# Mixture-of-experts block: gathers and scatter-adds of a fixed 128 slots, or of a size picked by the expert's count

## The chip, the cores and the metric

The kernel runs on one core of one Trainium2 chip. Times are device microseconds of one execution, lower is better. The kernel was timed three times before the change; the profile is of one of these executions.

## The reference, cut to what matters

One layer of a streaming encoder: 512 tokens of width 1024 pass a mixing sub-layer (an mLSTM group and a sparse attention group) and then a mixture-of-experts sub-layer. The change lies in the second one. 64 experts of width 256 are routed with 8 experts per token, so an expert sees 64 tokens on average:

```python
scores = jax.nn.sigmoid(hf @ w_router)          # (512, 64)
...                                             # 4 of 8 groups, then top 8 experts
gw = gw / jnp.sum(gw, axis=-1, keepdims=True) * ROUTE_SCALE
...
def body(y, args):
    tok_b, g_b, e_b = args
    xb = hf[tok_b]                              # gather the expert's tokens
    u = jax.nn.silu(xb @ w_gate[e_b]) * (xb @ w_up[e_b])
    yb = (u @ w_down[e_b]) * g_b[:, None]
    return y.at[tok_b].add(yb), None            # scatter-add
...
shared = (jax.nn.silu(hf @ ws_gate) * (hf @ ws_up)) @ ws_down
```

## The kernel before

Four stages run one after the other: input projections, attention, routing (`stage_route`) and experts (`stage_experts`). The names of the engines: TensorE (PE) multiplies, VectorE (DVE) and ScalarE (ACT) work elementwise, GpSimd (POOL) issues the indirect DMAs, SyncE (SP) the loads of weights.

Routing computes on VectorE for each token and expert a rank: `posm` holds the token's place among the expert's tokens, or -1. It also counts the tokens of each expert (`n_e`, L1420) to find experts with more than 128 tokens, whose further tiles go to a loop of extra tiles; a table `extra_tab` holds them.

The expert stage goes through the 64 experts in turns of eight (`turns`): a hardware loop of seven turns, and an eighth written out. Every engine runs its own `step` for an expert:

- VectorE builds `pick`, a 0/1 matrix that compares each slot's rank with the tokens' places (L1869). Before the change the slots' ranks come from a table `K_RANK`, loaded in the routing stage (L1215), which deals the ranks over the 128 slots: slot s has rank `16 * turn + (s >> 3)`, where `turn` runs over eight values. With 64 tokens, half of each run of eight slots is filled.
- TensorE multiplies `pick` with `token_and_gate` (L2005), which gives for each slot its token and gate; VectorE turns that into `row_numbers` (L1587). A slot without a token gets a row number of 512 or more.
- GpSimd gathers the rows of the expert four ahead into one of four buffers `xg` (L1591), always with 128 slots. `bounds_check` makes the DMA skip row numbers over 511. It then adds the results of the current expert to `y_rows` in DRAM (L1597), with 128 slots and the same check. Ahead of a gather it waits for the row numbers and for the buffer; ahead of a scatter for both halves of `yb` (L1839 of ScalarE, L1942 of VectorE) and for the scatter before it.
- TensorE transposes the gathered rows (L2012); ScalarE and VectorE split them and the weights into a high and a low part (L1798, L1893, L1790, L1889); TensorE multiplies three pairs of them (L2022), then transposes `u` (L2030) and multiplies by the down weights (L2077).
- ScalarE and VectorE write `yb`, two slots in turn, after the scatter that last used the slot has landed.
- SyncE loads 3 MB of weights per expert into a ring of four.

The four first gathers are issued ahead of the loop. The last two experts are not scattered: a matmul places them (L2122) and VectorE adds the sums that SyncE reads back (L1728, L1986).

The core of GpSimd's step before:

```python
if ahead(AHEAD):
    pool.wait_ge(s_idx, e + AHEAD + 1)
    pool.wait_ge(s_xp, e + 1)
    pool.sem_inc(s_passed, 1)
    gather_rows(pool, n % RING, (n + AHEAD) % UNROLL).then_inc(s_g[n % RING], 16)
if ahead(2):
    pool.wait_ge(s_ya, e + 2)
    pool.wait_ge(s_yd, e + 2)
    pool.wait_ge(s_sc, SC0 + 16 * e)
    pool.sem_inc(s_passed, 1)
    add_rows(pool, n % 2, n).then_inc(s_sc, 16)
```

Of the kernel before, what the change touches and what calls it, by code (L numbers as in the profile page):

```python
# [47 lines left out]
STEPS = (SEQ - 1) // CAP  # L48

# [35 lines left out]
K_RANK = K_SEL  # L85


def constants():

    k = np.zeros((P, K_W + P), np.float32)  # L90
# [19 lines left out]
    slot = np.arange(P)  # L110
    turn = 4 * ((slot >> 2 ^ slot >> 5) & 1) + (slot & 3)
    k[:, K_W:K_W + P] = 16 * turn + (slot >> 3)
# [28 lines left out]
def stage_in(nc, A, G):  # L141
# [4 lines left out]
    with ExitStack() as own:  # L146
# [150 lines left out]
        def _(act):  # L297
            step = Chain(act, ach)

            act.dma_start(k[:, :], A["consts"][:, 0:K_W]).then_inc(s_in, 16)  # L300
# [813 lines left out]
def stage_route(nc, A, G):  # L1114

    with ExitStack() as own:  # L1116
# [82 lines left out]
        def _(sp):  # L1199
# [15 lines left out]
            sp.dma_start(k[:, K_RANK:K_RANK + P], A["consts"][:, K_W:K_W + P]).then_inc(s_in, 16)  # L1215
# [81 lines left out]
        def _(dve):  # L1297
# [66 lines left out]
            dve.wait_ge(s_in, 48)  # L1364
# [55 lines left out]
            step(nc.vector.tensor_copy(n_e, ps[:, 7, NT * E_N:(NT + 1) * E_N]))  # L1420
            step(nc.vector.tensor_scalar(k_e, n_e, float(CAP), None, ALU.is_gt))
# [28 lines left out]
        def _(pe):  # L1450
# [48 lines left out]
            pe.wait_ge(s_in, 48)  # L1499
# [37 lines left out]
def stage_experts(nc, A, G):  # L1537

    with ExitStack() as own:
# [49 lines left out]
        def gather_rows(pool, slot, n):  # L1589

            return pool.indirect_dma_start(out=xg[slot], out_offset=None, in_=G.h2_rows,  # L1591
                                           in_offset=bass.IndirectOffsetOnAxis(ap=sidx[:, n:n + 1], axis=0),
                                           bounds_check=SEQ - 1, oob_is_err=False)

        def add_rows(pool, slot, n):

            return pool.indirect_dma_start(out=G.y_sums, out_offset=bass.IndirectOffsetOnAxis(ap=sidx[:, n:n + 1], axis=0),  # L1597
                                           in_=yb[:, slot, :], in_offset=None, compute_op=ALU.add,
                                           bounds_check=SEQ - 1, oob_is_err=False)
# [4 lines left out]
        with ExitStack() as inner:  # L1604
# [130 lines left out]
            def _(pool):  # L1735
# [12 lines left out]

                def step(t, n, ahead):
                    e = UNROLL * t + n  # L1750
                    if ahead(AHEAD):
                        pool.wait_ge(s_idx, e + AHEAD + 1)
                        pool.wait_ge(s_xp, e + 1)
                        pool.sem_inc(s_passed, 1)
                        gather_rows(pool, n % RING, (n + AHEAD) % UNROLL).then_inc(s_g[n % RING], 16)
                    if ahead(2):
                        pool.wait_ge(s_ya, e + 2)
                        pool.wait_ge(s_yd, e + 2)
                        pool.wait_ge(s_sc, SC0 + 16 * e)
                        pool.sem_inc(s_passed, 1)  # L1760
                        add_rows(pool, n % 2, n).then_inc(s_sc, 16)
# [100 lines left out]
            def _(dve):  # L1862
# [4 lines left out]
                def build_pick(e, slot):  # L1867
                    for i in range(NT):
                        ins = nc.vector.tensor_scalar(pick[:, slot, i, :], k[:, K_RANK:K_RANK + CAP],  # L1869
                                                      posm[:, bass.ds(NT * e + i, 1)], None, ALU.is_equal)  # L1870
                    ins.then_inc(s_pick, 1)
# [84 lines left out]
                def extra(j):  # L1956
                    e = expert_of(dve, j)
                    dve.wait_ge(x_added, j + 1)
                    for i in range(NT):
                        ins = nc.vector.tensor_scalar(pick[:, 0, i, :], k[:, K_RANK:K_RANK + CAP], G.extra_base[:, bass.ds(j, 1)],  # L1960
                                                      posm[:, bass.ds(NT * e + i, 1)], ALU.add, ALU.is_equal)
# [169 lines left out]
def build(nc, A, out):  # L2131
    with ExitStack() as ctx:
        def sb(name, shape, dt=F32):
            return ctx.enter_context(nc.sbuf_tensor(name, shape, dt))
# [17 lines left out]
        G.extra_base = sb("extra_base", [P, P])  # L2152
        G.extra_tab = sb("extra_tab", [1, P + 1], I32)
# [50 lines left out]
```

## Time and profile before

| what | value |
|---|---|
| median of 3 runs | 1099.28 us (1097.76 to 1099.4) |
| profiled execution | 1097.76 us |
| its span, first to last instruction | 1095.8 us |
| TensorE busy | 1025.9 us (94%) |
| VectorE busy | 836.6 us (76%) |
| ScalarE busy | 524.7 us (48%) |
| GpSimd busy | 185.4 us (17%) |
| granted TensorE clock, mean | 0.976 |
| experts, from the first pass of the loop to its end | about 430 to 1070 us of the span |

The busy times are of the whole span. What bounds a stage is read from its own windows and waits. GpSimd's busy time in the expert stage is the writing of descriptors for its DMAs; a row's landing is a time of its own.

### The profile page before, as it was taken

How to read it: one execution, taken by the hardware profiler on the slowest of the kernel's cores; microseconds unless marked ns; L12 is line 12 of the kernel's file. 1: busy time of each engine (PE TensorE's matmuls, PEld its weight loads, DVE VectorE, ACT ScalarE, POOL GpSimd, SP SyncE). 2: the span in 40 equal slices, each digit the busy share in tenths (PEclk: the TensorE clock that was granted, in tenths of full speed). 3: DMA queues.
4: the chain of work that ended last, by engine and by line, in shares of the span. 5: the costliest groups of instructions: out<-in, count | busy, mean ns of one | idle time of the engine just before them, and what ended most of it. 6: DMA issues, size and time to landing. Idle time of an engine off the chain costs nothing.

```text
span 1095.8 us, 15133 instructions
## 1 busy us (share of the span) xinstructions
PE 1025.9 (94%) x4777; PEld 730.0 (67%) x4778; DVE 836.6 (76%) x1479; ACT 524.7 (48%) x610; POOL 185.4 (17%) x144
## 2 busy tenths in 40 slices
PE   0899998879998989999999999999999999999995
PEld 0798888657446546667667667667667767767762
DVE  4886899887574756878878878888888788787765
ACT  3425464264122035555555555555555555555532
POOL 0000000100000031222222222222232222222210
PEclk9899999899997999999999999999999999999998
DMA  9775210330786347999999999999999999999833
GB/s 356 256 272 192 82 38 1 132 120 1 266 323 264 121 131 262 341 370 356 355 377 359 344 354 357 359 360 356 356 358 345 356 362 364 365 369 361 289 62 120
DMA packets 89189, 296.24 MB, mean 270 GB/s; under 512 B 17169, under 2 KB 29629, under 8 KB 79677
## 3 DMA queue, kind: packets, MB, share of 16 engines
q1 hardware_dynamic: 69332, 259.18, 63.0%
q0 software_dynamic: 18304, 33.60, 12.5%
q10 hardware_dynamic: 1514, 2.97, 0.7%
q8 instruction: 21, 0.34, 0.1%
q14 instruction: 18, 0.15, 0.0%
HBM read 289.39 MB, written 39.32 MB: 300 GB/s over the span
## 4 chain that ended last, share of the span: by engine, by line
PE 61%; DVE 2%; DMA 1%; issue 0%; ACT 0%; POOLq 0%; DVEq 0%
PE ps L2022 32%; PE ps L2077 20%; PE ps L2012 6%; PE ps L2030 1%; PE ps L2122 1%; DMA xg<-h_rows,row_numbers 1%; PE ps L2005 1%; DVE main L1996 0%; DVE main L1986 0%; PE ps L2040 0%; DVE pick L1869 0%; DVE xt L1997 0%; DVE w_gate_up_lo L1889 0%; DVE xT_lo L1893 0%; ACT xT_hi L1798 0%
## 5 line engine op out<-in xcount | busy, mean ns | idle before, releaser
L1889 DVE TENSOR_TENSOR w_gate_up_lo<-side,w_gate_up_hi 128x2048 fp32r<-128x2048 f32 x64 | 146.7, 2292 | 63.4 <-ACT w_gate_up_hi L1790 63.4
L1889 DVE TENSOR_TENSOR w_gate_up_lo<-main,w_gate_up_hi 128x2048 fp32r<-128x2048 f32 x64 | 146.7, 2292 | 63.4 <-ACT w_gate_up_hi L1790 63.4
L1790 ACT ACTIVATE w_gate_up_hi<-main 128x2048 fp32r<-128x2048 f32 x64 | 122.2, 1910 | 72.1 <-PE ps L2022 72.1
L1790 ACT ACTIVATE w_gate_up_hi<-side 128x2048 fp32r<-128x2048 f32 x64 | 122.1, 1909 | 70.2 <-PE ps L2022 68.9
L1597 POOL DMA_INDIRECT y_rows<-yb,row_numbers x62 | 102.8, 1657 | 304.1 <-issue 193.5
L2022 PE MATMUL ps<-w_gate_up_hi,xT_hi 128*128 128x512 f32 x512 | 144.2, 403 | 0.8 <-DVE xT_lo L1893 0.8
L2022 PE MATMUL ps<-w_gate_up_hi,xT_lo 128*128 128x512 f32 x512 | 137.5, 390 | 0.0
L2022 PE MATMUL ps<-w_gate_up_lo,xT_hi 128*128 128x512 f32 x512 | 137.4, 390 | 0.0
L2022 PEld LDWEIGHTS ps<-w_gate_up_lo,xT_hi 128*128 128x128 f32 x512 | 96.1, 188 | 21.2
L2022 PEld LDWEIGHTS ps<-w_gate_up_hi,xT_lo 128*128 128x128 f32 x512 | 96.1, 188 | 21.2
L2022 PEld LDWEIGHTS ps<-w_gate_up_hi,xT_hi 128*128 128x128 f32 x512 | 91.8, 189 | 17.3 <-issue 1.5
L1798 ACT ACTIVATE xT_hi<-ps 128x1024 fp32r<-128x1024 f32 x64 | 65.5, 1024 | 44.9 <-PE ps L2012 44.9
L1893 DVE TENSOR_TENSOR xT_lo<-ps,xT_hi 128x1024 fp32r<-128x1024 f32 x64 | 77.9, 1217 | 2.6 <-ACT xT_hi L1798 2.5
L1591 POOL DMA_INDIRECT xg<-h_rows,row_numbers x48 | 53.5, 1114 | 136.7 <-DVE row_numbers L1587 131.3
L1839 ACT ACTIVATE yb<-ps,found 128x512 f32<-128x512 f32 x64 | 44.0, 688 | 50.0 <-PE ps L2077 50.0
L2077 PE MATMUL ps<-rows,uT 128*128 128x512 f32 x128 | 57.7, 593 | 1.0 <-DVE uT L1902 1.0
L1869 DVE TENSOR_SCALAR pick<-consts,place_in_expert 128x128 bf16<-128x128 f32 x256 | 57.4, 297 | 0.8 <-PEq L1116 0.8
L2077 PE MATMUL ps<-side,uT 128*128 128x512 f32 x128 | 57.6, 592 | 0.0
L2077 PE MATMUL ps<-maskb,uT 128*128 128x512 f32 x128 | 57.6, 592 | 0.0
L2077 PE MATMUL ps<-main,uT 128*128 128x512 f32 x128 | 57.6, 592 | 0.0
L1454 PE MATMUL ps<-side,catT 128*128 128x512 f32 x128 | 55.5, 593 | 1.1 <-PEq L733 1.1
L2012 PE MATMUL ps<-consts,xg 128*128 128x128 f32 x384 | 54.2, 284 | 0.9 <-DMA xg<-h_rows,row_numbers 0.9
(307 smaller groups left out, 1543.8 us busy)
## 6 DMA issues: line engine op xcount, KB each, us to landing
side<-in_w_exp_gate SPq DMA_DIRECT2D x60, 512.0 KB, 7.9
side<-in_w_exp_up SPq DMA_DIRECT2D x60, 512.0 KB, 10.3
main<-in_w_exp_gate SPq DMA_DIRECT2D x60, 512.0 KB, 8.1
main<-in_w_exp_up SPq DMA_DIRECT2D x60, 512.0 KB, 10.5
side<-in_w_ada SPq DMA_DIRECT2D x20, 1024.0 KB, 7.7
main<-in_w_exp_down SPq DMA_DIRECT2D x16, 1024.0 KB, 7.1
maskb<-in_w_exp_down SPq DMA_DIRECT2D x16, 1024.0 KB, 6.9
side<-in_w_exp_down SPq DMA_DIRECT2D x16, 1024.0 KB, 7.0
```

Of the source, the lines that this page charges most:

```text
L1454: ins = nc.tensor.matmul(ps[:, 2 * i + half, :], catT[:, f, i * P:(i + 1) * P], wout[:, f, 512 * half:512 * (half + 1)], start=f == 0, sto ...
L1591: return pool.indirect_dma_start(out=xg[slot], out_offset=None, in_=G.h2_rows, in_offset=bass.IndirectOffsetOnAxis(ap=sidx[:, n:n + 1], ax ...
L1597: return pool.indirect_dma_start(out=G.y_sums, out_offset=bass.IndirectOffsetOnAxis(ap=sidx[:, n:n + 1], axis=0), in_=yb[:, slot, :], in_o ...
L1790: nc.scalar.activation(whi[:, half], wgu[n % RING][:, :, HALF * half:HALF * (half + 1), :] .rearrange("p m c f -> p c m f"), ACT.Copy).the ...
L1798: nc.scalar.activation(xhi[:, :, :], ps[:, 0:2, :].rearrange("p b (c t) -> p (b c) t", t=P)[:, :, 0:CAP], ACT.Copy).then_inc(s_xhi, 1)
L1839: nc.scalar.activation(yb[:, n % 2, 0:512], ps[0:CAP, 4, :], ACT.Copy, scale=found[:, n, 1:2]).then_inc(s_ya, 1)
L1869: ins = nc.vector.tensor_scalar(pick[:, slot, i, :], k[:, K_RANK:K_RANK + CAP], posm[:, bass.ds(NT * e + i, 1)], None, ALU.is_equal)
L1889: nc.vector.tensor_tensor(wlo[:, half], src, whi[:, half].bitcast(F32), ALU.subtract).then_inc(s_wlo, 1)
L1893: nc.vector.tensor_tensor(xlo[:, :, :], ps[:, 0:2, :].rearrange("p b (c t) -> p (b c) t", t=P)[:, :, 0:CAP], xhi[:, :, :].bitcast(F32), AL ...
L2012: ins = nc.tensor.transpose(ps[:, c // 4, (c % 4) * P:(c % 4) * P + CAP], xg[n % RING][:, c:D:KC], ident[0:CAP, 0:CAP])
L2022: ins = nc.tensor.matmul(ps[0:CAP, 2 + slot, :], xp[:, HALF * half + c, :], wp[:, half, c].rearrange("p m f -> p (m f)"), start=half == 0 ...
L2077: ins = nc.tensor.matmul(ps[0:CAP, 4 + half, :], uT[:, n % 2, f, :], wd[n % RING][:, f, 512 * half:512 * (half + 1)], start=f == 0, stop=f ...
```

## The change

The table of ranks goes, and with it its load: slot s has rank s (`K_IOTA`), so an expert's tokens fill the first slots. The counts are kept as integers in SBUF (`count_tab`). In each step GpSimd reads the count of the expert into a register, goes down a tree of comparisons to the smallest of 11 sizes (48, 56, ..., 120, 128) that holds it, and issues a gather or a scatter of just so many slots. The four gathers ahead of the loop keep 128 slots, and so do the extra tiles. The scatter has no `bounds_check` any more: slots between the count and the size add to padding rows 512 and up of `y_rows`, which nobody reads.

```diff
+MEAN = SEQ * 8 // E_N
+
+SIZES = [*range(MEAN - 16, CAP, 8), CAP]
...
-    slot = np.arange(P)
-    turn = 4 * ((slot >> 2 ^ slot >> 5) & 1) + (slot & 3)
-    k[:, K_W:K_W + P] = 16 * turn + (slot >> 3)
...
-            sp.dma_start(k[:, K_RANK:K_RANK + P], A["consts"][:, K_W:K_W + P]).then_inc(s_in, 16)
...
-            dve.wait_ge(s_in, 48)
+            dve.wait_ge(s_in, 32)
...
             step(nc.vector.tensor_copy(n_e, ps[:, 7, NT * E_N:(NT + 1) * E_N]))
+            nc.vector.tensor_copy(G.count_tab[:, :], n_e[0:1, :])
...
-            pe.wait_ge(s_in, 48)
+            pe.wait_ge(s_in, 32)
...
-        def gather_rows(pool, slot, n):
-
-            return pool.indirect_dma_start(out=xg[slot], out_offset=None, in_=G.h2_rows,
-                                           in_offset=bass.IndirectOffsetOnAxis(ap=sidx[:, n:n + 1], axis=0),
+        def gather_rows(pool, slot, n, rows=CAP):
+
+            return pool.indirect_dma_start(out=xg[slot][0:rows, :], out_offset=None, in_=G.h2_rows,
+                                           in_offset=bass.IndirectOffsetOnAxis(ap=sidx[0:rows, n:n + 1], axis=0),
                                            bounds_check=SEQ - 1, oob_is_err=False)
 
-        def add_rows(pool, slot, n):
-
-            return pool.indirect_dma_start(out=G.y_sums, out_offset=bass.IndirectOffsetOnAxis(ap=sidx[:, n:n + 1], axis=0),
-                                           in_=yb[:, slot, :], in_offset=None, compute_op=ALU.add,
-                                           bounds_check=SEQ - 1, oob_is_err=False)
+        def add_rows(pool, slot, n, rows=CAP):
+
+            return pool.indirect_dma_start(out=G.y_sums, out_offset=bass.IndirectOffsetOnAxis(ap=sidx[0:rows, n:n + 1], axis=0),
+                                           in_=yb[0:rows, slot, :], in_offset=None, compute_op=ALU.add)
...
+                def by_size(count, sizes, move):
+
+                    if len(sizes) == 1:
+                        move(sizes[0])
+                        return
+                    half = len(sizes) // 2
+                    with pool.If(count > sizes[half - 1]):
+                        by_size(count, sizes[half:], move)
+                    with pool.Else():
+                        by_size(count, sizes[:half], move)
+
+                def count_of(e):
+                    return pool.value_load(G.count_tab[0:1, bass.ds(e, 1)], min_val=0, max_val=SEQ)
+
...
-                        gather_rows(pool, n % RING, (n + AHEAD) % UNROLL).then_inc(s_g[n % RING], 16)
+                        count = count_of(e + AHEAD)
+                        by_size(count, SIZES, lambda rows: gather_rows(pool, n % RING, (n + AHEAD) % UNROLL, rows).then_inc(s_g[n % RING], 16))
...
-                        add_rows(pool, n % 2, n).then_inc(s_sc, 16)
+                        count = count_of(e)
+                        by_size(count, SIZES, lambda rows: add_rows(pool, n % 2, n, rows).then_inc(s_sc, 16))
...
-                        ins = nc.vector.tensor_scalar(pick[:, slot, i, :], k[:, K_RANK:K_RANK + CAP],
+                        ins = nc.vector.tensor_scalar(pick[:, slot, i, :], k[:, K_IOTA:K_IOTA + CAP],
                                                       posm[:, bass.ds(NT * e + i, 1)], None, ALU.is_equal)
...
+        G.count_tab = sb("expert_counts", [1, E_N], I32)
```

## Rows read from the trace of the kernel before

**Rows 1.** The page, head and its part 1: busy us, share, instructions.

```profile
span 1095.8 us, 15133 instructions
...
PE 1025.9 (94%) x4777; PEld 730.0 (67%) x4778; DVE 836.6 (76%) x1479; ACT 524.7 (48%) x610; POOL 185.4 (17%) x144
```

**Rows 2.** Waits of TensorE, 370 to 1050 us: us in total, times, longest.

```profile
PE ps L2012 <- DMA xg<-h_rows,row_numbers: 0.9, 1, 0.9
PE ps L2022 <- DVE xT_lo L1893: 0.8, 1, 0.8
```

**Rows 3.** Windows, one turn of the loop: busy us per engine, clock, DMA share, GB/s.

```profile
517.96:599.90 81.94, 81.94 (x369) 57.34 (x368) 66.16 (x104) 46.48 (x41) 22.39 (x16) 1.00 1.02 364
```

**Rows 4.** The scatter's line, L1597: durations in ns, and landing.

```profile
L1597 POOL DMA_INDIRECT y_rows<-yb,row_numbers x62: 1549/1580/3597, 435.9 to 1059.2; - x62
...
DMA to landing us min/median/max: 4.2/8.7/10.6
```

**Rows 5.** Timeline of GpSimd, 585 to 625 us: start, us, what, idle before.

```profile
590.77 3.21 POOL L1597 DMA_INDIRECT y_rows<-yb,row_numbers  x1 [6.06 <-DMA y_rows<-yb,row_numbers]
...
601.51 2.72 POOL L1597 DMA_INDIRECT y_rows<-yb,row_numbers  x1 [6.19 <-DMA y_rows<-yb,row_numbers]
...
610.43 1.58 POOL L1597 DMA_INDIRECT y_rows<-yb,row_numbers  x1 [4.86 <-DMA y_rows<-yb,row_numbers]
614.41 1.04 POOL L1591 DMA_INDIRECT xg<-h_rows,row_numbers  x1 [2.41 <-DVE row_numbers L1587]
620.21 1.58 POOL L1597 DMA_INDIRECT y_rows<-yb,row_numbers  x1 [4.76 <-issue]
```

**Rows 6.** Timeline of ScalarE and VectorE, 600 to 624 us.

```profile
600.48 2.29 DVE L1889 TENSOR_TENSOR w_gate_up_lo<-main,w_gate_up_hi 128x2048 fp32r<-128x2048 f32 x1 [1.46 <-ACT w_gate_up_hi L1790]
...
605.87 0.69 ACT L1839 ACTIVATE yb<-ps,found 128x512 f32<-128x512 f32 x1 [0.70 <-PE ps L2077]
...
608.20 0.74 DVE L1942 TENSOR_SCALAR yb<-ps,found 128x512 f32<-128x512 f32 x1
...
610.73 2.29 DVE L1889 TENSOR_TENSOR w_gate_up_lo<-side,w_gate_up_hi 128x2048 fp32r<-128x2048 f32 x1 [1.46 <-ACT w_gate_up_hi L1790]
```

**Rows 7.** The read of a count of extra tiles, L1661, on GpSimd's sequencer.

```profile
L1661 POOLq TENSOR_LOAD <-extra_tab x1: 493/493/493, 1059.1 to 1059.1; - x1
L1661 POOLq FUSED_REGOPS  x1: 173/173/173, 1059.6 to 1059.6; - x1
```

**Rows 8.** The branch behind it, L1662.

```profile
L1662 POOLq COMPARE_BRANCH  x1: 53/53/53, 1059.9 to 1059.9; - x1
```

**Rows 9.** Chain that ended last, 300 to 440 us: start, us, what.

```profile
401.38 6.46 DMA xg<-h_rows,row_numbers
...
407.89 1.16 PE ps L2012 x8
```

**Rows 10.** The page, part 3: queue, packets, MB, share of 16 engines.

```profile
q1 hardware_dynamic: 69332, 259.18, 63.0%
q0 software_dynamic: 18304, 33.60, 12.5%
...
q8 instruction: 21, 0.34, 0.1%
```

**Rows 11.** Timeline, 1040 to 1096 us, and the landing of L1728.

```profile
1064.81 1.75 SPq L1728 DMA_DIRECT2D main<-y_rows  x4
...
1073.57 1.22 DVE L1986 TENSOR_TENSOR main<-ps,main 128x1024 f32<-128x1024 f32 x1 [2.75 <-PE ps L2122]
...
DMA to landing us min/median/max: 3.2/5.3/7.3
```

**Rows 12.** Timelines of SyncE, TensorE and VectorE in the routing stage.

```profile
286.68 0.50 SPq L1215 DMA_DIRECT2D consts<-in_consts  x1
...
342.48 8.98 PE L1468 MATMUL ps<-arena 128*128 128x64 f32 x48 [2.94 <-DVE arena L1336]
...
385.42 0.29 DVE L1442 COPY extra_base<-ps 128x128 f32<-128x128 f32 x1 [3.16 <-PE ps L1526]
```

More of the change, by code:

```diff
@@ L82 @@
 K_W = K_SINI + NT * ROT_I
-K_RANK = K_SEL
 def constants():
-    k = np.zeros((P, K_W + P), np.float32)
+    k = np.zeros((P, K_W), np.float32)
     i = np.arange(P)
@@ L298, in _ @@
             step = Chain(act, ach)
-            act.dma_start(k[:, :], A["consts"][:, 0:K_W]).then_inc(s_in, 16)
+            act.dma_start(k[:, :], A["consts"]).then_inc(s_in, 16)
             act.dma_start(gpre[:, :], A["g_mix_pre"].rearrange("a (p c) -> (a p) c", c=KC)).then_inc(s_in, 16)
@@ L1959, in extra @@
                     for i in range(NT):
-                        ins = nc.vector.tensor_scalar(pick[:, 0, i, :], k[:, K_RANK:K_RANK + CAP], G.extra_base[:, bass.ds(j, 1)],
+                        ins = nc.vector.tensor_scalar(pick[:, 0, i, :], k[:, K_IOTA:K_IOTA + CAP], G.extra_base[:, bass.ds(j, 1)],
                                                       posm[:, bass.ds(NT * e + i, 1)], ALU.add, ALU.is_equal)
```

## The prediction

> **What bounds the kernel now.** I read the page first: span, busy shares, queues. TensorE is busy 94% of the span [rows 1]. Then the windows of the expert loop: in a turn of eight experts TensorE is busy for all of its 81.94 us, so an expert costs 81.94 / 8 = 10.24 us, the clock is granted in full, and the DMA share is 1.02 [rows 3]. TensorE's own waits from 370 to 1050 us are four entries that sum to 4.8 us, all of them before the loop is in step (the two that matter here are shown) [rows 2]. So in the loop only what makes TensorE wait can cost time, and nothing that the change does to GpSimd or the DMA queues can give time there. But the DMA engines have hardly any room (1.02 counts overlapping packets), so a cost there is not free either.
>
> Then GpSimd in one period. It issues a gather (1.04 us of descriptor work at 614.41) and a scatter-add (1.58 us at 610.43 and 620.21), and is idle the rest [rows 5]. The scatter of an expert can go once VectorE has written its half of `yb` (608.20 + 0.74 = 608.94) and the previous scatter has landed [rows 6]. A scatter lands 8.7 us after issue at the median, 4.2 at the least [rows 4]: 610.43 + 8.7 = 619.1, against a DVE end of 608.94 + 10.24 = 619.2. The two releasers tie, which is why the waits name now one, now the other. The landing is next needed when ScalarE writes the same slot of `yb` two experts later: 605.87 + 20.48 = 626.35 [rows 6]. So a landing has 7.2 us of cover, and issue to issue the chain of scatters takes 8.7 plus some 0.9 us of the sequencer = 9.6 us of a 10.24 us period.
>
> **The change part by part.**
> *Load of the count.* Twice per expert GpSimd's sequencer reads an integer from SBUF. The one such read in the trace takes from 1059.1 to the branch behind it at 1059.9, 0.8 us (0.493 load, 0.173 register work and small gaps) [rows 7, 8]. Taken: 0.8.
>
> *The tree.* 11 sizes are 3 or 4 levels. A branch shows 53 ns [rows 8]; with the refetch behind it I take 0.15 to 0.25 us per level, 0.5 to 1.0 us in all. Nothing in the trace shows several in a row; the ends are 4 x 0.053 = 0.2 and, at the load's own price per level, 4 x 0.5 = 2.0. Taken: 0.7, as the loop's own branch is the nearest thing.
> So each gather and each scatter is issued 1.5 us later (1.0 to 2.8). For the gather this is nothing: it is four experts ahead, its transposes come two periods later, and its landing median is shorter than a scatter's. Behind it on GpSimd's queue stands the scatter, 4 to 6 us later, which has room for 1.5.
>
> *The scatter.* It would go at 610.4 + 1.5 = 611.9. That is inside VectorE's subtraction of 2.29 us from 610.73 to 613.02 [rows 6]. The trace has that case: the scatter at 601.51 began 1.0 us into a subtraction (600.48) and took 2.72 us instead of 1.58, ending 1.46 us after the subtraction did; that of 590.77 took 3.21 [rows 5]. So I expect scatter descriptors ready at about 613.0 + 1.3 = 614.3 instead of 612.0. The cost on the chain is then 2.3 us, and 9.6 + 2.3 = 11.9 is more than 10.24. What excuses it is the weights: the least landing is 4.2 us and the median 8.7, because in the loop the rows wait behind weight packets. Being ready later costs less than one for one: the two slow issues in a row (590.77 and 601.51, together 2.8 us more descriptor work) are followed by 610.43 and 620.21, back in step, with no wait of TensorE [rows 2, 5]. I take it that a scatter ready 2.3 us later lands 0 to 1 us later, and that the 7.2 us cover the rest. Cost: 0. If that cover were not there, it is rival 1.
>
> *Fewer rows.* The reference's router on these inputs gives counts from 37 to 100, mean 64; no extra tile. Rounded up to a size the 64 experts take 4360 slots instead of 8192. Rows beyond the count were already skipped: queue 0 moved 33.60 MB [rows 10], which is 8200 rows of 4 KB, the real ones. So the data stays; what goes is 60 empty descriptors per transfer, and the scatter gains 264 padding rows. A real row costs at most 12.5% x 16 x 1095.8 / 8200 = 0.27 us of an engine and at least a weight packet's 63.0% x 16 x 1095.8 / 69332 = 0.16 us [rows 1, 10]. 264 rows x 0.27 / 16 = 4.5 us over 62 experts and 16 engines: 0.07 us per expert, hidden under TensorE. Shorter descriptor work (1.58 down to perhaps 0.9) lies on GpSimd and is worth nothing to TensorE.
>
> *The order of slots.* Before, ranks are dealt over the slots so that each run of eight slots holds the same number of real rows. Now they are packed at the front. In the loop the smaller transfer evens that out. But the four gathers ahead of the loop still take 128 slots, and the first of them is on the chain of waits: 6.46 us from 401.38 [rows 9], and TensorE starts only then. Expert 0 has 59 tokens: with eight neighbouring slots per engine (my reading of the table that goes) an engine moves 8 rows instead of 4. That is 4 x 0.16 to 4 x 0.27 = 0.6 to 1.1 us, or nothing if the last engine is held by something else. Taken: +0.6, since a gather is a plain copy like a weight packet.
>
> *The rest.* SyncE loses one DMA issue of 0.50 us at 286.68, and the third count of the semaphore; the router's matmuls that wait on it start at 342.48, behind a transposition [rows 12], so nothing. One more copy on VectorE (about 0.2 us) stands ahead of a 3.16 us wait for TensorE at 385.42 [rows 12]: nothing. At the end the last scatter lands up to 3 us later; the sums are read at 1064.81 and land 5.3 us later at the median, about 1070, but are first used at 1073.57 when TensorE's tile is there [rows 11]: 3.5 us of cover, nothing.
>
> Sum: +0.6. The profiled execution took 1097.76 us (span 1095.8 and 1.96 around it), so 1098.4; the median of the runs is 1.5 above it, 1099.28, so 1099.9.
>
> **The rivals.**
> 1. *The chain of scatters sets the pace.* Place: the wait for the previous scatter ahead of each one. For: 9.6 us of 10.24 already, and 1.5 to 2.3 more in front. Against: the recovery after the slow issues. It decides once landing plus sequencer work passes 10.24 and stays there. With half of the 2.3 us not absorbed the chain takes 10.75: 0.5 x 60 experts less 7.2 of cover = +23 us; with all of it, 1.7 x 60 - 7 = +95. Taken +25.
> 2. *Uneven engines.* Sizes of 56, 72, 88 and 104 (25 of 64 experts) don't divide by 16. If such a transfer runs on fewer engines, a size of 88 puts 8 rows or more on each instead of 6. The loaded engine then carries some 0.6 row more per expert, 0.6 x 2 x 0.27 = 0.3 us, and if the engines are full (share 1.02) 60 x 0.3 = 18 us less what the four-deep ring of weights covers: +3 to +18. Against: weights land in 8 to 10 us and are used tens of us later.
> The Trainium skill (DMA: Bandwidth & Descriptors, "Why a DMA increments its semaphore by 16 and not by 1") has such a rule: the engines used are the largest number up to 16 that divides the slowest dimension, which would be 14, 12, 11 and 13 here, with an exception for some direct copies. No row of before shows a transfer of such a size.
> 3. *Code fetch.* The loop on GpSimd grows from about 100 to some 750 instructions, and jumps in it. A fetch is one packet of 16 KB, 0.34 MB / 21 [rows 10]; if GpSimd stands still for each, as long as the slowest landing (10.6 us) [rows 4], a stall passes the 7.2 us of cover by 3.4, and seven turns give up to +24; with one fetch in two of them slow, +5 to +12.
> The Trainium skill (Runtime: NRT & Kernel Launch, "Instruction fetch mechanics") says that a jump out of the two blocks of 256 instructions that are held forces a fetch before anything runs. No row of before shows such a stall.
> 4. *Faster*, by what the first gather or the end might gain from the emptier queue: at most the 4.8 us of TensorE's waits; -2.5.
>
> **How the numbers follow.** No change 0.60, rival 1 0.12, rival 2 0.10, rival 3 0.12, rival 4 0.06. What a measurement here can tell is 0.2%, 2.2 us; part of no change (a dearer first gather) could pass it by little. So faster 0.06, same 0.61, slower 0.33. The range: the likeliest case spans 1097.2 (the runs' own low end) to 1102.5; to leave out no more than 2 in 10 it takes in rivals 2 and 3 up to 1110.
>
> **What would show it.** In the profile after: TensorE still busy for all of a turn of 81.9 us and no new entry in its waits; GpSimd's idle time before a scatter with a load and three or four branches in it; scatters of 2 to 3 us beside the subtraction, or under 1.2 us; landings earlier than 8.7 us after issue; the first gather 0.6 us longer. It is wrong if ScalarE or VectorE waits for the scatter's landing at `yb`, if turns are longer than 82 us, or if GpSimd shows gaps of 5 us at page borders.

## The result, and the profile after

The changed kernel takes 1128.09 us (median of 4 runs, 1127.16 to 1131.14) where the kernel before takes 1099.28: a ratio of 1.027 [1.0248, 1.0292], 28.8 us slower. The forecast was 1099.9 us, no change, in a range that ended at 1110.

The page of the changed kernel (an execution of 1132.51 us): head, part 1, two lines of part 3 and two of part 6. The last number of a line of part 6 is the median from issue to landing.

```profile
span 1130.7 us, 16022 instructions
...
PE 1037.0 (92%) x4777; PEld 733.0 (65%) x4778; DVE 836.9 (74%) x1480; ACT 521.8 (46%) x610; POOL 234.5 (21%) x145
...
q0 software_dynamic: 12208, 34.62, 13.4%
q14 instruction: 68, 0.56, 0.1%
...
side<-in_w_exp_gate SPq DMA_DIRECT2D x60, 512.0 KB, 9.6
side<-in_w_exp_up SPq DMA_DIRECT2D x60, 512.0 KB, 23.9
```

TensorE runs as many matmuls as in [rows 1] in a span that is 34.9 us longer, and is busy for 11.1 us more of it. Queue 0 carries 6096 fewer packets than in [rows 10], but 1.02 MB more. The second line of the weights is the surprise: the up weights land 23.9 us after their issue. On the page of the kernel before the same line reads:

```profile
side<-in_w_exp_up SPq DMA_DIRECT2D x60, 512.0 KB, 10.3
```

Windows from 450 to 1000 us, first of the kernel after, then of the kernel before (columns as in [rows 3]; POOL is the last busy time):

```profile
450.00:1000.00 550.00, 532.77 (x2356) 369.80 (x2355) 421.95 (x664) 295.41 (x256) 177.75 (x102) 0.99 1.02 336
```

```profile
450.00:1000.00 550.00, 550.00 (x2467) 385.01 (x2467) 443.57 (x698) 312.12 (x268) 147.26 (x108) 1.00 1.01 358
```

Before, TensorE had no gap in 550 us. Now 17.2 us of them are gaps, and the matmul records are 4.5% fewer (2356 to 2467). The DMA engines are by their share as full as before and move 6% less (336 to 358 GB/s). That share is a mean of 16 engines and can't tell whether one of them is short: with the packing alone, below, it is 0.93 in the same window, and that kernel is slower still.

The waits of the kernel after, 430 to 1090 us (us in total, times, longest), those that a DMA ended:

```profile
ACT w_gate_up_hi L1802 <- DMA side<-in_w_exp_up: 54.1, 17, 6.6
ACT w_gate_up_hi L1802 <- DMA main<-in_w_exp_up: 45.7, 17, 5.3
ACT yb L1851 <- DMA y_rows<-yb,row_numbers: 20.3, 13, 4.3
...
PE ps L2024 <- DMA xg<-h_rows,row_numbers: 9.6, 4, 5.2
```

Two things are late at ScalarE: the weights, and the landing of a scatter (L1851 is the write of `yb`, L1839 before). A third is late at TensorE itself: gathered rows, which it waits for four times, 9.6 us in all. The chain of waits, 585 to 640 us, shows the second in one of the turns where it leads:

```profile
589.97 10.18 DMA y_rows<-yb,row_numbers
...
600.25 0.29 POOLq L1757
600.57 0.15 POOLq L1757
600.81 0.06 POOLq L1751
...
601.15 0.65 issue
...
602.06 9.16 DMA y_rows<-yb,row_numbers
...
613.40 8.44 DMA y_rows<-yb,row_numbers
```

Here a scatter is in flight for 8.4 to 10.2 us; then GpSimd reads the count (L1757), goes down the tree (L1751) and issues the next, 1.9 us after the landing. 589.97 to 602.06 to 613.40 is 12.1 and 11.3 us for an expert in place of 10.24.

And GpSimd's sequencer stands still once a turn. The loop's own branch, L1680, from 595 to 612 us (ns, then first and last start):

```profile
L1680 POOLq COMPARE_BRANCH  x1: 50/50/50, 602.0 to 602.0; - x1
L1680 POOLq FUSED_REGOPS  x1: 63/63/63, 607.2 to 607.2; - x1
```

5.2 us lie between the jump back and the first instruction behind it; a packet of the instruction queue q14 starts in this gap, at 605.5 us. The six turns behind the first have 5.1 to 7.0 us there, and four of them 1.0 to 1.9 us more at one of the next branches of the tree; with one of 2.0 us near the end that is 41 us in all. Queue q14 has 68 packets, 18 before.

This standstill reaches TensorE. The gather that stands behind it in GpSimd's program, and TensorE's transposes of its rows (timelines of GpSimd and of TensorE, us):

```profile
609.42 1.02 POOL L1588 DMA_INDIRECT xg<-h_rows,row_numbers  x1 [5.86 <-issue]
```

```profile
618.61 1.97 PE L2024 MATMUL ps<-consts,xg 128*128 128x128 f32 x8 [5.22 <-DMA xg<-h_rows,row_numbers]
```

TensorE stands from 613.4 to 618.6 us, and its clock falls with it. Windows (the third number from the end is the granted clock, 0.50 of 2.4 GHz):

```profile
617.40:624.20 6.80, 5.59 (x13) 3.43 (x14) 1.96 (x2) 2.82 (x2) 0.35 (x1) 0.50 0.99 318
```

So this gap costs its 5.2 us and then matmuls at 1.2 GHz. Another such stretch lies from 706.1 to 709.5 us; before the change the clock is 1.00 from 398.8 to 1088 us. TensorE is busy for 9.0 us of the two, which at full clock would be half of that: an estimate of 4.5 of the 11.1 us of longer busy time. No view shows what the rest is.

### The profile page after: what moved, and what is told of

Its sections match the earlier page's. It is cut to its first block, busy times and chain, and to the rows that moved or that the text cites. A ratio compares the mean times of both kernels' runs of the same rounds, so it can differ in the third digit from the quotient of the medians.

```text
span 1130.7 us, 16022 instructions
## 1 busy us (share of the span) xinstructions
PE 1037.0 (92%) x4777; PEld 733.0 (65%) x4778; DVE 836.9 (74%) x1480; ACT 521.8 (46%) x610; POOL 234.5 (21%) x145
## 4 chain that ended last, share of the span: by engine, by line
DMA 37%; PE 13%; issue 7%; POOLq 3%; DVE 3%; SPq 2%; ACT 1%; POOL 0%; DVEq 0%; ACTq 0%
DMA y_rows<-yb,row_numbers 28%; PE ps L2034 6%; DMA side<-in_w_exp_up 5%; PE ps L2089 4%; DMA main<-in_w_exp_up 2%; POOLq L1757 2%; DMA xg<-h_rows,row_numbers 1%; SPq L1573 1%; PE ps L2024 1%; PE ps L2134 1%; POOLq L1751 1%; ACT w_gate_up_hi L1802 1%; DVE main L2008 0%; DVE w_gate_up_lo L1901 0%; DVE pick L1881 0%
## 5 line engine op out<-in xcount | busy, mean ns | idle before, releaser
L1594 POOL DMA_INDIRECT y_rows<-yb,row_numbers x62 | 116.2, 1874 | 375.3 <-issue 311.4
L1588 POOL DMA_INDIRECT xg<-h_rows,row_numbers x48 | 81.4, 1695 | 86.6 <-issue 68.1
L1851 ACT ACTIVATE yb<-ps,found 128x512 f32<-128x512 f32 x64 | 43.9, 685 | 56.9 <-PE ps L2089 36.6
L2024 PE MATMUL ps<-consts,xg 128*128 128x128 f32 x384 | 55.6, 289 | 12.1 <-DMA xg<-h_rows,row_numbers 12.1
L1881 DVE TENSOR_SCALAR pick<-consts,place_in_expert 128x128 bf16<-128x128 f32 x256 | 63.1, 320 | 0.8 <-PEq L1113 0.8
L2089 PE MATMUL ps<-maskb,uT 128*128 128x512 f32 x128 | 60.7, 619 | 0.0
## 6 DMA issues: line engine op xcount, KB each, us to landing
side<-in_w_exp_up SPq DMA_DIRECT2D x60, 512.0 KB, 23.9
main<-in_w_exp_up SPq DMA_DIRECT2D x60, 512.0 KB, 24.6
maskb<-in_w_exp_down SPq DMA_DIRECT2D x16, 1024.0 KB, 20.4
```

The source lines that it names most:

```text
L1588: return pool.indirect_dma_start(out=xg[slot][0:rows, :], out_offset=None, in_=G.h2_rows, in_offset=bass.IndirectOffsetOnAxis(ap=sidx[0:ro ...
L1851: nc.scalar.activation(yb[:, n % 2, 0:512], ps[0:CAP, 4, :], ACT.Copy, scale=found[:, n, 1:2]).then_inc(s_ya, 1)
L1881: ins = nc.vector.tensor_scalar(pick[:, slot, i, :], k[:, K_IOTA:K_IOTA + CAP], posm[:, bass.ds(NT * e + i, 1)], None, ALU.is_equal)
L2024: ins = nc.tensor.transpose(ps[:, c // 4, (c % 4) * P:(c % 4) * P + CAP], xg[n % RING][:, c:D:KC], ident[0:CAP, 0:CAP])
L2089: ins = nc.tensor.matmul(ps[0:CAP, 4 + half, :], uT[:, n % 2, f, :], wd[n % RING][:, f, 512 * half:512 * (half + 1)], start=f == 0, stop=f ...
```

## The experiments

Each ran in several rounds beside the kernel before; ratios are against it, with their 95% interval, and differences in us are between the medians of the same set of runs. In the diffs the first kernel is the one named.

**Are the sizes that don't divide by 16 the cause?** The changed kernel, each leaf of the tree rounded up to a multiple of 16:

```diff
-                        move(sizes[0])
+                        move((sizes[0] + 15) // 16 * 16)
```

> The changed kernel with the same tree and the same count reads, but each of the eleven leaves moves its size rounded up to a multiple of 16 (48, 64, 64, 80, 80, 96, 96, 112, 112, 128, 128). Theory A (sizes that 16 doesn't divide run on fewer DMA engines, the weights on those engines fall behind): most of the 28.8 us comes back, 1100 to 1106 us, and the up weights land again in 10 to 12 us at the median instead of 24. Theory B (the count read and the tree, 1.1 us, stand in the chain from scatter to scatter): it is as in the changed kernel, so 1122 us or more, a little more for the added padding rows. Theory C (GpSimd stands still about 5 us for code at the loop's end, once per turn): also 1122 or more.

1129.77 us, 1.0266 [1.0244, 1.0288]: no better than the change itself, the up weights still at 23.4. ScalarE's waits for weights fell from 99.8 to 90.3 us, those for a scatter rose from 20.3 to 35.6. These sizes alone are not what costs the 29 us. (Rounding up also adds padding rows; no run has the one without the other.)

**The tree without the packing.** The kernel before with the count read and the tree of 11 leaves ahead of each transfer; every leaf issues the same 128 slots, dealt as before:

```diff
-                        add_rows(pool, n % 2, n).then_inc(s_sc, 16)
+                        count = count_of(e)
+                        by_size(count, SIZES, lambda rows: add_rows(pool, n % 2, n).then_inc(s_sc, 16))
```

> The kernel before (dealt slots, bounds checks, 128 slots everywhere) with the count read and the tree of eleven leaves put in, each leaf moving 128 slots. It has all of the control flow and code of the change and none of its effect on the transfers. Theory A: the time of before, 1098 to 1102 us. Theory B: the chain is 1.1 us longer per expert, 1115 to 1135 us. Theory C: seven stalls of 5 us, of which each passes the 7.2 us of cover little or not: 1100 to 1125 us, with the lost time next to the turns' ends.

1138.08 us (four runs from 1127 to 1142), 1.0304 [1.0253, 1.0355], +37 us. Its up weights land in 10.2 us, on time. What leads is the other late thing; its waits from 430 to 1090 us:

```profile
ACT yb L1859 <- DMA y_rows<-yb,row_numbers: 121.6, 38, 4.6
PE ps L2032 <- DMA xg<-h_rows,row_numbers: 27.2, 11, 5.6
```

**The packing without the tree.** The kernel before, always 128 slots, with rank s in slot s:

```diff
-                        ins = nc.vector.tensor_scalar(pick[:, slot, i, :], k[:, K_RANK:K_RANK + CAP],
+                        ins = nc.vector.tensor_scalar(pick[:, slot, i, :], k[:, K_IOTA:K_IOTA + CAP],
```

> The kernel before with the tokens packed into the first slots and 128 slots in every transfer, no tree. Each run of eight slots is either full or empty, so if a transfer gives neighbouring slots to one DMA engine, eight engines carry eight real rows and the others none. Theory A (uneven engines are what costs): clearly slower than before, 1105 to 1150 us, with late weights. Theories B and C: 1098 to 1102 us, as no control flow is added.

1165.53 us, 1.0592 [1.0575, 1.061]: one line, the same rows and bytes, +64 us. (The same edit in the loop of extra tiles does nothing here: there are none.) Its weights are late, and its scatters too:

```profile
side<-in_w_exp_up SPq DMA_DIRECT2D x60, 512.0 KB, 25.2
```

```profile
ACT yb L1839 <- DMA y_rows<-yb,row_numbers: 96.8, 38, 5.4
ACT w_gate_up_hi L1790 <- DMA main<-in_w_exp_up: 82.5, 32, 5.2
ACT w_gate_up_hi L1790 <- DMA side<-in_w_exp_up: 71.5, 28, 4.8
```

So the change has two parts that each cost alone about what the whole costs, or more, and they leave different marks: the tree late scatters with weights on time, the packing late weights and late scatters.

**The delay by itself.** The kernel before with two reads of the count ahead of each transfer and no tree, so with short code:

```diff
+                        count = count_of(e)
+                        count = count_of(e)
                         add_rows(pool, n % 2, n).then_inc(s_sc, 16)
```

> The kernel before (dealt slots, 128 in every transfer) with two reads of the count ahead of each gather and each scatter, behind their waits, and no tree. That puts about 1.1 to 1.2 us in front of each transfer, as the change does (median 1.95 us instead of 0.84 from the scatter's wait to its issue), with no branches and hardly more code. Theory B (the delay in the chain from scatter to scatter is the cost): 1115 to 1140 us. Theory C (what costs is that GpSimd stands still about 5 us per turn, for code that isn't there): 1099 to 1104 us.

1117.73 us, 1.0151 [1.0091, 1.0211]. From releaser to issue a scatter now takes 2.0 us, 0.84 before; nothing stands still. Its page, part 4, and its waits:

```profile
DMA y_rows<-yb,row_numbers 38%; PE ps L2044 6%; POOLq L1765 4%; PE ps L2099 4%; DMA xg<-h_rows,row_numbers 1%; PE ps L2034 1%; PE ps L2144 1%; DVE main L2018 0%; DVE main L2008 0%; PE ps L2062 0%; DVE pick L1891 0%; DVE xt L2019 0%; PE ps L
```

```profile
ACT yb L1861 <- DMA y_rows<-yb,row_numbers: 156.8, 46, 5.6
```

1.15 us more between landing and issue, and 46 writes of `yb` wait: +17 us. It's the chain of scatters, shown alone. The second experiment, with the same delay at the median, costs +37. Its trees also hold GpSimd up between landing and issue (1.1 us at one branch at 613.0, 1.8 us at 703.6) and TensorE waits 27.2 us for gathers there, 10.6 here; no run separates these from the delay.

**The same tree, ahead of the scatter's waits.** As the second experiment (dealt, 128 slots, 11 leaves), but the scatter's waits stand in the leaf, so the sequencer reads and branches while the last scatter is in flight:

```diff
+                        def add(rows):
+                            pool.wait_ge(s_ya, e + 2)
+                            pool.wait_ge(s_yd, e + 2)
+                            pool.wait_ge(s_sc, SC0 + 16 * e)
+                            pool.sem_inc(s_passed, 1)
+                            add_rows(pool, n % 2, n).then_inc(s_sc, 16)
```

> The kernel with dealt slots, 128 in every transfer and the tree of eleven leaves, with the scatter's read and tree ahead of its waits. The transfers are those of before and the wait-to-issue time of the scatter is 0.84 us again; the code is as long as in the changed kernel or longer. Theory B: 1099 to 1106 us. Theory C: as slow as with the tree behind the waits, 1125 us or more.

1100.77 us, 1.0001 [0.9989, 1.0012]. The whole 3% of the second experiment is gone, though the code is as long and the standstills are still there (5.1 to 5.9 us after the loop's branch, 48 us in all). Windows of this kernel, its longest DMA wait outside GpSimd, and the landing of its up weights:

```profile
450.00:1000.00 550.00, 550.00 (x2472) 384.84 (x2471) 445.54 (x698) 311.89 (x270) 220.18 (x107) 1.00 1.01 358
```

```profile
ACT yb L1862 <- DMA y_rows<-yb,row_numbers: 12.1, 9, 2.0
```

```profile
side<-in_w_exp_up SPq DMA_DIRECT2D x60, 512.0 KB, 19.6
```

TensorE has no gap. In this form a standstill costs nothing: what cost 3% was the reading and branching between the landing of one scatter and the issue of the next. The weights land 9 us later than before, and nobody waits for them: a landing of 19.6 us is still covered. Whether weights are late is read from ScalarE's waits, not from their landing alone.

**The same in the changed kernel.** The scatter's waits moved into the leaf, the rest as changed; and once more with the leaves rounded to multiples of 16:

> The changed kernel with the scatter's count read and tree ahead of its three waits (the waits stand in the leaves), so that they pass while GpSimd waits anyway. Theory A: little changes, 1120 to 1130 us. Theory B: most comes back, 1099 to 1108 us. Theory C: little changes, as the stall at the loop's end stays.

> The changed kernel with both repairs: every size rounded up to a multiple of 16, and the scatter's read and tree ahead of its waits. Theory A with B (uneven engines for sizes that 16 doesn't divide, and the delay in the scatter chain, are each enough to slow it): 1099 to 1106 us. Theory D (rows packed into low partitions slow the DMA engines whatever the size): still 1115 us or more, with late weights.

1144.33 us, 1.0383 [1.0359, 1.0406], and 1147.32 us, 1.0425 [1.0399, 1.0451]: +43 and +48 us, where the change and its rounded form have +29. A scatter is issued 0.83 us after its releaser again, and the late scatters are gone (5.9 us of waits), but the late weights have grown:

```profile
ACT w_gate_up_hi L1805 <- DMA side<-in_w_exp_up: 74.0, 24, 8.0
ACT w_gate_up_hi L1805 <- DMA main<-in_w_exp_up: 48.9, 17, 6.0
ACT yb L1854 <- DMA y_rows<-yb,row_numbers: 5.9, 7, 1.4
```

With the one bound taken away the other stands higher.

**What the packing costs, by the rows per engine.** Five kernels without count or tree, in which an expert takes its first 64 tokens and the tokens beyond 64 are left out. They differ in where those 64 rows stand. First dealt over the 128 slots, then packed in transfers of 64, 72 and 80 slots:

```diff
+    k[:, K_W:K_W + P] = np.where(slot < 64, slot, 999)
...
-                        add_rows(pool, n % 2, n).then_inc(s_sc, 16)
+                        add_rows(pool, n % 2, n, 72).then_inc(s_sc, 16)
```

> The pair of the kernel with 64 low slots: the kernel before with 128 dealt slots, of which those of rank 64 and more are never filled; the same tokens are moved and the same left out. Every run of eight slots holds four rows at most. All theories: 1098 to 1101 us, weights landing in 8 to 11 us.

> The kernel before, packed, with exactly 64 slots in each gather and scatter of the loop (slots 0 to 63) and no tree; an expert's tokens beyond 64 are left out. All 16 DMA engines can take four rows, but all rows lie in SBUF partitions 0 to 63. Theory D (rows packed into the low partitions are what makes the weights late, by contention there): slower than its pair with dealt slots by 10 us or more, the up weights landing in 20 us or more. Theory A (uneven engines only): like its pair, about 1099 us.

> The kernel with 64 low slots, but 72 slots in each transfer, of which the last eight never hold a token; the same tokens are moved, those beyond 64 are left out. Theory A (72 slots run on 12 engines of 6): 64 rows fall on 10.7 engines, up to 6 on one instead of 4, so 1110 us or more. If 72 slots were split as 5 on 15 engines: like its partner with 80 slots. Theory D: like the kernel with 64 slots, 1103 us.

> The partner with 80 slots in each transfer: 16 engines of 5, 64 rows on 12.8 engines, 5 on one at most. The same tokens are moved and left out. Theory A: between the kernels with 64 and 72 slots, 1103 to 1112 us, and clearly faster than that with 72. Theory D: 1103 us.

| the 64 rows in | us | ratio | up weights land in |
|---|---|---|---|
| 128 slots, dealt | 1100.65 | 1.0003 [0.9991, 1.0016] | 10.6 us |
| 64 slots | 1102.80 | 1.0034 [1.0011, 1.0057] | 23.2 us |
| 80 slots, 16 of them empty | 1117.09 | 1.0152 [1.0124, 1.0179] | 23.8 us |
| 72 slots, 8 of them empty | 1131.52 | 1.0292 [1.0267, 1.0316] | 24.6 us |

The same rows are moved in each. If a transfer's slots are cut into as many equal runs of neighbours as engines take part, the busiest engine holds 4 rows with 128 dealt and with 64 slots, and 5 with 80 slots in 16 runs. 72 slots can't be cut into 16: in 12 runs the busiest holds 6. In the order of the table: 4, 4, 5, 6 rows, and 0, 2, 17 and 32 us. The packed 128 slots of the third experiment are runs of 8, and +64. The waits of the kernel with 72 slots:

```profile
ACT w_gate_up_hi L1790 <- DMA main<-in_w_exp_up: 53.0, 15, 5.5
ACT w_gate_up_hi L1790 <- DMA side<-in_w_exp_up: 42.9, 10, 5.5
ACT yb L1839 <- DMA y_rows<-yb,row_numbers: 4.9, 7, 0.7
```

They are late weights almost alone. The landing of the up weights doesn't grow in step with the cost: 23.2 us cost 2 us here, 24.6 cost 32, and 19.6 cost nothing above.

A load has landed when its last share has. Each load raises its semaphore in 16 steps, whose times the trace holds; I read each step as the share of one DMA engine. For the down weights (1 MB, alone on their semaphore) issued from 450 to 1000 us, the medians of the eighth, the fifteenth and the last step after the issue:

| kernel | 8th | 15th | 16th |
|---|---|---|---|
| before | 5.6 | 6.6 | 7.0 |
| tree behind the waits, dealt | 5.3 | 6.5 | 6.9 |
| tree ahead of the waits, dealt | 5.7 | 6.8 | 16.5 |
| packed, 128 slots | 6.7 | 20.4 | 25.4 |
| 64 rows in 72 slots | 8.8 | 21.9 | 23.8 |
| the change | 7.3 | 8.8 | 23.2 |
| three sizes, tree ahead (below) | 16.9 | 22.0 | 22.7 |
| three sizes by 11 leaves, ahead (below) | 8.0 | 9.8 | 25.6 |

With the packing alone several shares are late and half or more are not: the engines are unevenly loaded. In the first two kernels of the table all shares land together. In the change itself fifteen shares land within 8.8 us and one at 23.2. Which engine a share belongs to the trace doesn't say.

The fifth asks whether the small rest of 64 slots comes from using only the low partitions. Every second group of four experts uses partitions 64 to 127 for its rows; row numbers and gates don't belong together there, and tokens beyond 64 are left out:

```diff
+        def half_of(n):
+            at = 64 * (n // 4 % 2)
+            return at, at + 64
```

> The kernel with 64 slots per transfer, but for the second four experts of every eight the gathered rows go to SBUF partitions 64 to 127 and the scattered rows come from there, so that the gather in flight and the scatter beside it are in opposite halves. The row numbers stay those of slots 0 to 63, so in these experts rows and gates don't match; the amount of data, descriptors and work is the same. Theory D (rows in the low half of the partitions get in each other's and the weights' way): up weights land in less than 16 us instead of 23, 1100 us. Otherwise as with the low half, 1103 us with weights in 23 us.

1102.03 us, 1.0016 [1.0003, 1.003]; up weights 20.9. That is about half of the rest, and the intervals overlap: at this size it can't be told.

**A transfer of fewer slots with even runs.** The kernel before with 112 slots, dealt as 16 runs of 7, and no tree:

```diff
-    k[:, K_W:K_W + P] = 16 * turn + (slot >> 3)
+    k[:, K_W:K_W + P] = np.where(slot < 112, 16 * (slot % 7) + slot // 7, 999)
```

> The kernel before with 112 slots in every transfer of the loop instead of 128, and the ranks dealt over sixteen runs of seven slots (all tokens fit, no tree). Theory A: the engines stay even, 1098 to 1101 us. If a cut transfer as such were slower: 1103 us or more.

1100.93 us, 0.9998 [0.9983, 1.0012]. Shorter transfers cost nothing and give nothing, though the up weights land in 19.3 us here.

**Short code in the changed kernel.** The change with three sizes only, first with the tree where the change has it, then ahead of the scatter's waits; and at last the tree of 11 leaves again, ahead of the waits, with each leaf rounded up to one of the three sizes, so that the transfers are the same and only the code is long:

```diff
-SIZES = [*range(MEAN - 16, CAP, 8), CAP]
+SIZES = [MEAN, 96, CAP]
```

```diff
-                        move(sizes[0])
+                        move(min(r for r in (MEAN, 96, CAP) if r >= sizes[0]))
```

> The changed kernel with three sizes, 64, 96 and 128, all multiples of 16: a tree of two levels and code that is a quarter as long, with read and tree behind the waits. Theory B: the wait-to-issue time falls from 1.95 to about 1.65 us only, so 1110 us or more. Theory C (long code): near 1100 us, as the stalls at the turns' ends are gone.

> The changed kernel with three sizes (64, 96, 128) and the scatter's read and tree ahead of its waits: short code, sizes that 16 divides, no delay in the chain. Theory B: the 10 us that the version with three sizes still lost were the chain's, so 1099 to 1104 us. If packed rows are what is left: 1108 us or more.

> The pair of the version with three sizes and the tree ahead: the same three sizes and so the same transfers, but chosen by the tree of eleven leaves, with all of its code. Theory C (GpSimd stands still 5 to 7 us per turn for code, and where the transfers are slow too nothing covers it): 1120 us or more. Otherwise like its pair.

| kernel | us | ratio |
|---|---|---|
| three sizes, behind the waits | 1110.29 | 1.0094 [1.0071, 1.0116] |
| three sizes, ahead | 1115.78 | 1.0146 [1.0119, 1.0173] |
| three sizes by 11 leaves, ahead | 1161.12 | 1.055 [1.0512, 1.0589] |

From the page of the third kernel, then of the second:

```profile
q14 instruction: 83, 0.68, 0.2%
```

```profile
q14 instruction: 21, 0.17, 0.0%
```

Three sizes win back 18 of the 29 us. Between the last two only the length of the code differs: 83 packets of instructions in place of 21, some 50 us of standstills in place of 2, and +45 us. The same long code cost nothing in the dealt kernel. Their waits, third kernel first, then second:

```profile
ACT w_gate_up_hi L1805 <- DMA side<-in_w_exp_up: 102.3, 32, 7.1
...
ACT w_gate_up_hi L1805 <- DMA main<-in_w_exp_up: 80.3, 28, 5.7
```

```profile
ACT w_gate_up_hi L1805 <- DMA main<-in_w_exp_up: 51.3, 16, 5.0
ACT w_gate_up_hi L1805 <- DMA side<-in_w_exp_up: 48.9, 17, 5.1
```

It is the late weights again that grow. The table of shares shows how: with three sizes and short code most shares are late by about as much; with the long code fifteen are early (9.8 us) and one is at 25.6. One late share of sixteen is the mark of all kernels with the 11 leaves except the tree behind the waits with dealt slots, whose loop is slowed by its scatters; in the dealt kernel with the tree ahead it lands at 16.5 us, which is still covered, and no kernel with short code has that mark. So by this reading the long code burdens one DMA engine. What it adds to the DMA queues is the packets of q14: in the dealt kernel with the tree ahead 67 of them start from 450 to 1000 us, 4 before, with 0.31 us each at the median. That these all go through one engine is the likely reason and not shown, as the trace doesn't name the engine of a packet. The 62 packets more of the last pair would be 19 us on it; a part of the +45 is also the clock, whose mean over the span is 0.961 with the long code and 0.973 with the short.

## Why the prediction was wrong, point by point

**What bounds the kernel.** Right: TensorE sets the loop, with full DMA engines beside it. "A cost there is not free either" was written down and then not followed into the sum.

**Load of the count and the tree.** Forecast 0.8 + 0.7 = 1.5 us later. The read is 0.29 + 0.15 us with gaps in the chain above, not 0.49 + 0.17, and from releaser to issue the median went from 0.84 to 1.95 us: 1.1, inside 1.0 to 2.8.

**Scatter beside the subtraction.** The 2.3 us were too dear. The scatter's line in the kernel after:

```profile
L1594 POOL DMA_INDIRECT y_rows<-yb,row_numbers x62: 1389/1588/3484, 439.0 to 1098.7; - x62
...
DMA to landing us min/median/max: 4.2/8.6/11.6
```

The median is that of [rows 4], and the mean rose only from 1.66 to 1.87 us (part 5 of the pages); the scatter as a rule doesn't fall into the subtraction, because the whole chain slid.

**"For the gather this is nothing".** Not quite: TensorE waits 9.6 us for gathers, and the longest wait, 5.2 us, is that behind the standstill shown above. The lead of four experts is used up when GpSimd itself has slid behind its scatters.

**"Being ready later costs less than one for one ... Cost: 0".** This is the first step that failed. The landing median is 8.6 us where it was 8.7 [rows 4]: a scatter issued later lands as much later. 8.6 + 1.95 = 10.55 us for an expert is 0.31 more than 10.24, so the 7.2 us of cover are used up after some 23 experts and the other 39 pay about 12 us, an estimate from these medians. The kernel with the reads alone shows the step in isolation, +17 us for 1.15. The "recovery" in [rows 5] was no proof: two dear issues were paid from cover, and the chain before had 0.6 us of room per period to rebuild it. With the delay in every period there is no room left to rebuild. The 7.2 us were a stock; I treated them as an income.

**Rival 1** named this mechanism, with the right place and the right sign (+25 at a chance of 0.12). Its condition, landing plus sequencer work over 10.24, could be reckoned from [rows 4] and my own 1.5 us: 8.7 + 0.9 + 1.5 = 11.1. It deserved to be the forecast.

**Fewer rows.** The bytes were right: 1.02 MB more are 249 rows of 4 KB, I had 264. That fewer slots bring nothing the 112 dealt slots show; no run shows what the padding rows cost by themselves. The descriptor work did not halve: a scatter's median is 1.43 us with 64 slots, 1.58 with 128.

**"In the loop the smaller transfer evens that out".** The second step that failed, and it was asserted without a number. Cutting the empty slots off the end doesn't even out the rest: the rows of an expert fill some engines at up to 8 apiece and leave others short, where the dealt table, in runs of eight slots, left no engine more than about a row above another. Of the 64 rows one or two more on the busiest engine are +17 and +32 us. What I overlooked is the share of 1.02 [rows 3]: on full engines an uneven load isn't averaged, and the last share sets every weight load (25.4 us with the packing alone, where half of the shares land within 6.7).

**Rival 2** had this mechanism (+3 to +18) but tied it to sizes that don't divide by 16. Without them the change is no faster, and with 80 slots, which do divide, 64 rows cost 17 us: it is the length of the run that counts. The 0.3 us an expert that I had for it were also too few; 32 us over 60 experts are 0.5.
For the transfers of 72 slots the Trainium skill's rule (DMA: Bandwidth & Descriptors, "Why a DMA increments its semaphore by 16 and not by 1") gives 12 engines of 6 rows, for 80 slots 16 of 5. The times agree: 72 slots take 1131.52 us, 80 take 1117.09. By the exception of that section (16 engines, each with a sixteenth of the partitions, rounded up) the busiest would have 5 in both.

**Rival 3, code fetch.** The standstills are there, 5.1 to 7.0 us a turn against my 10.6, in six of the seven turns. The packet of 16 KB was read off q8, whose 21 packets did not change; GpSimd's are those of q14, 8 KB each. In the dealt kernel with the tree ahead they cost nothing; in the packed one with three sizes the long code costs 45 us, and one late share of sixteen is its mark, in the change as well. I had priced only the standstill, not the load on a DMA engine. How much of the change's own 29 us is the long code's stays open; the short one wins back 18, with other sizes.
The Trainium skill (Runtime: NRT & Kernel Launch, "Instruction fetch mechanics") says that a taken branch out of the blocks that are held must wait for a fetch. The row of L1680 agrees: 5.2 us between the jump and the next instruction, with a packet of q14 between them.

**The first gather.** Forecast +0.6. From the chain of waits of the kernel after, 395 to 440 us:

```profile
401.52 8.10 DMA xg<-h_rows,row_numbers
...
409.66 1.15 PE ps L2024 x8
```

8.10 us in place of 6.46 [rows 9]: +1.6. The reason was right and its price two to three times too low, and it was the warning for the loop: one packed transfer, ahead of the loop, already lands 25% later.

**The load, the copy, the end of the routing stage: no cost.** TensorE starts its transposes 1.77 us later than in [rows 9], of which 1.64 are the gather; 0.14 are left for all of these.

**What the 28.8 us are made of.** The parts don't add: the tree alone is +37, the packing alone +64, both together, with fewer slots, +29; shorter transfers give back much of the packing's cost, since their runs are shorter too (64 tokens in 64 slots: +2). Late scatters and late weights take turns in the chain of waits, and what takes away one raises the other. It stays open why the tree ahead of the waits makes the packed kernels slower (+14 us with 11 sizes, +4 with three), where it freed the dealt one; with 11 sizes its code is also longer, 83 packets of q14 against 68.

No kernel here beats the one before: its loop has no gap of TensorE to win. The two that equal it are the tree ahead of the waits with dealt slots (1100.77) and 112 dealt slots (1100.93).

## What to carry to other kernels

When the work of a period ties with a chain of transfers, add what you put into the chain to landing and issue and compare the sum with the period; cover that isn't renewed each period is gone after a few dozen of them. Put reads and branches ahead of the wait, where they lie beside the flight, if the chain is the bound. With DMA engines full, don't go by their mean share, but count the rows on the busiest engine for each transfer: an order of rows that looks arbitrary in a table may be there to deal them evenly, and taking it out cost 6% here. Long, branching code brings packets of instructions to the same engines; with uneven transfers it cost 4% more, with even ones nothing.

## What the hardware showed that was not expected

- Among 64 rows in a transfer, 6 instead of 4 on the busiest engine cost 32 us over 60 experts. All tokens in 128 packed slots, runs of 8, cost 64 us.
- A transfer of 72 slots is dearer than one of 80 with the same 64 rows: 1131.52 and 1117.09 us.
- A jump back over long code let GpSimd's sequencer stand for 5.1 to 7.0 us while the DMA engines were full. An instruction packet of its queue holds 0.56 MB / 68 = 8 KB.
- With such code one of the 16 shares of a weight load lands late and the others don't: 16.5 us against 6.8 with dealt slots, 23.2 against 8.8 in the change.
- Up weights that landed 19.3 to 19.6 us after their issue instead of 10.3 cost nothing (tree ahead of the waits and 112 slots, both dealt).
- The writing of descriptors hardly follows the number of slots: a gather takes 0.96 us with 64 and 1.04 with 128 (medians).
